# Gathers issued between the slot-sum steps, 20 dots a pick, and 112 candidates in the second top-16

### What is the reference?

```python
def chunk(xb):
    q = (xb @ w_q).reshape(PEER_CHUNK, PEER_HEADS, D_KEY)
    s1 = jnp.einsum('thc,hkc->thk', q[..., :D_HALF], keys1)     # 128 keys, 8 heads
    s2 = jnp.einsum('thc,hkc->thk', q[..., D_HALF:], keys2)
    v1, i1 = lax.top_k(s1, 16)
    v2, i2 = lax.top_k(s2, 16)
    cand = (v1[..., :, None] + v2[..., None, :]).reshape(.., 256)
    cand_idx = (i1[..., :, None] * 128 + i2[..., None, :]).reshape(.., 256)
    sc, j = lax.top_k(cand, 16)
    idx = jnp.take_along_axis(cand_idx, j, axis=-1)
    g = jax.nn.softmax(sc, axis=-1)
    act = gelu(einsum('thkd,td->thk', u[idx], xb))
    return einsum('thk,thkd->td', g * act, v[idx])
```

### Which lines change?

GpSimd calls `one_more` (one gather) after each step of `find_slots` for the four picks beside `u_part`. VectorE does two dots at each of the ten stages of these picks, 20 a pick for 14; then 15 lone dots for 5, and 33 in the scatter stretch for 55. The weights of tile 1 are made in the middle of the third pick instead of after it, those of tile 2 after ten lone dots instead of right after the fourth pick. The first transpose of slots comes after block 60 instead of 56. The second top-16 looks at 4 x 16 + 12 x 4 = 112 sums instead of 256, and the indices are worked out from the shorter numbering.

```diff
-DOTS_A_PICK = 14
-EXP_AFTER = [12, 40, 78]
-SL_AFTER = [56, 82]
+FULL_A, PART_B = 4, 4
+NCAND = FULL_A * TK + (TK - FULL_A) * PART_B
+DOTS_A_PICK = 20
+EXP_AFTER = [12, 42, 76]
+SL_AFTER = [60, 82]
-LONE_DOTS = 5
+LONE_DOTS = 15
+DOTS_TO_WEIGH = 10
 def dots_at(b):
-    return 2 if (b - SCATTER_FROM) % 4 == 1 else 1
+    return 0 if (b - SCATTER_FROM) % 4 == 3 else 1
...
-        def find_slots(layer, i, hh):
+        def find_slots(layer, i, hh, between=lambda: None):
...
                 steps.add(g.tensor_tensor(eq4, eq4, I16F[0:r, n % 2, half:8:2, :].unsqueeze(2).to_broadcast([r, 4, TK, TK]), ALU.mult))
+                between()
                 steps.wait()
                 for w in (8, 4, 2):
                     steps.add(g.tensor_tensor(eq[:, :, 0:w], eq[:, :, 0:w], eq[:, :, w:2 * w], ALU.add))
+                    between()
                     steps.wait()
...
+                else:
+                    ins.then_inc(slots_found, 1)
+                between()
...
+            def one_more():
+                if sent[0] == SLOTS // 2:
+                    g.wait_ge(idx_ready, 2 * layer + 2)
+                gather(layer, sent[0])
+                sent[0] += 1
             for p in range(4):
...
-                find_slots(layer, 1 + p // 2, p % 2)
+                while sent[0] < (p + 1) * DOTS_A_PICK + GRING:
+                    one_more()
+                find_slots(layer, 1 + p // 2, p % 2, one_more)
...
+            full = CAND[0:nr, :, 0:FULL_A * TK].rearrange("p h (a b) -> p h a b", b=TK)
+            part = CAND[0:nr, :, FULL_A * TK:NCAND].rearrange("p h (a b) -> p h a b", b=PART_B)
...
-            steps.add(v.tensor_scalar(JB[0:nr, :], J[0:nr, :], 15, None, ALU.bitwise_and))
+            steps.add(v.tensor_scalar(JB[0:nr, :], J[0:nr, :], 2, None, ALU.logical_shift_right))
...
-            steps.add(v.tensor_copy(JAF[0:nr, :], JA[0:nr, :]))
-            steps.add(v.tensor_copy(JBF[0:nr, :], JB[0:nr, :]))
+            steps.add(v.scalar_tensor_tensor(out=JAF[0:nr, :], in0=JB[0:nr, :], scalar=float(FULL_A * (TK - PART_B) // PART_B), in1=JA[0:nr, :],
+                                             op0=ALU.subtract, op1=ALU.max))
+            steps.wait()
+            steps.add(v.tensor_scalar(JSF[0:nr, :], JAF[0:nr, :], float(PART_B), float(FULL_A * (TK - PART_B)), ALU.mult, ALU.add))
+            steps.wait()
+            steps.add(v.scalar_tensor_tensor(out=JSF[0:nr, :], in0=JAF[0:nr, :], scalar=float(TK), in1=JSF[0:nr, :], op0=ALU.mult, op1=ALU.min))
+            steps.wait()
+            steps.add(v.tensor_tensor(JBF[0:nr, :], J[0:nr, :], JSF[0:nr, :], ALU.subtract))
...
-                    for _ in range(min(4, left[0])):
+                    if p == 2 and left[0] == DOTS_A_PICK // 2:
+                        weigh(layer, 1)
+                    for _ in range(2):
...
-                if p % 2 == 0:
-                    weigh(layer, p // 2)
-            weigh(layer, NT - 1)
+                if p == 0:
+                    weigh(layer, 0)
...
-            for _ in range(LONE_DOTS):
+            for n in range(LONE_DOTS):
+                if n == DOTS_TO_WEIGH:
+                    weigh(layer, NT - 1)
```

### What did one profiled run look like?

One profiled execution on the slowest core, in us unless ns is written; L12 is line 12 of the kernel. 1 busy time (PEld: TensorE's weight loads), 2 busy tenths in 40 slices (PEclk: granted clock), 3 DMA queues, 4 the chain that ended last, 5 costly groups with the idle time before them and its releaser, 6 DMA issues. The chain is left out here.

```text
span 2276.7 us, 31004 instructions
## 1 busy us (share of the span) xinstructions
PE 2143.9 (94%) x11999; PEld 1912.5 (84%) x11999; DVE 1297.8 (57%) x2887; ACT 519.0 (23%) x1509; POOL 751.9 (33%) x710
## 2 busy tenths in 40 slices
PE   7899999799999999998989999999869999999993
PEld 5559999799999999994545555999869999999993
DVE  1636477759885555543123233747776997554557
ACT  1401111139960000000112120121105993000000
POOL 2001555444343333420021000154554544333332
PEclk9999999899999999998989999999979999999997
DMA  6140788678889999984342115078867999999995
GB/s 213 75 169 1 271 318 324 258 290 309 296 323 410 409 409 409 408 317 148 130 169 83 56 75 203 1 271 334 333 226 291 348 330 363 409 409 409 409 409 196
DMA packets 180387, 615.06 MB, mean 270 GB/s; under 512 B 19860, under 2 KB 21908, under 8 KB 179984
## 3 DMA queue, kind: packets, MB, share of 16 engines
q1 hardware_dynamic: 101392, 327.75, 38.1%
q0 software_dynamic: 78848, 285.31, 33.2%
HBM read 608.77 MB, written 4.22 MB: 269 GB/s over the span
## 5 line engine op out<-in xcount | busy, mean ns | idle before, releaser
L835 PE MATMUL bank<-x_transposed,expert_rows 128*128 128x208 f32 (+1 forms) x4096 | 711.4, 334 | 0.0
L864 PE MATMUL bank<-act,expert_rows 128*128 128x208 f32 (+1 forms) x4096 | 693.6, 333 | 3.2 <-DVE act L1540 2.9
L864 PEld LDWEIGHTS bank<-act,expert_rows 128*128 128x128 f32 x4096 | 692.8, 190 | 3.8 <-DVE act L1540 3.2
L835 PEld LDWEIGHTS bank<-x_transposed,expert_rows 128*128 128x128 f32 x4096 | 692.8, 191 | 0.3 <-issue 0.2
L1492 DVE SCALAR_TENSOR_TENSOR x_nat<-gathered_rows,gather_w,x_nat 128x1024 f32<-128x1024 f32 x256 | 328.7, 1284 | 294.9 <-DMA gathered_rows<-peer_v,gather_idx 293.9
L1484 DVE CUSTOM_DVE_ANT_0 gathered_rows<-gathered_rows,x_nat 128x1024 f32<-128x1024 f32 x256 | 329.8, 1304 | 178.1 <-DMA gathered_rows<-peer_u,gather_idx 177.8
L648 POOL DMA_INDIRECT gathered_rows<-peer_u,gather_idx x256 | 292.1, 1141 | 388.8 <-DVE u_dot_x L1484 296.1
L648 POOL DMA_INDIRECT gathered_rows<-peer_v,gather_idx x256 | 244.5, 955 | 387.4 <-DVE x_nat L1492 363.5
L633 POOL TENSOR_TENSOR hit<-hit,top_idx_f 128x1024 f32<-128x1024 f32 (+2 forms) x24 | 58.4, 2434 | 448.4 <-DVE hit L1457 448.4
L1109 ACT ACTIVATE hot_b<-hot_b,slots_t 128x128 f32<-128x128 f32 x400 | 164.9, 482 | 3.3
L1020 ACT ACTIVATE ln_std<-ln_mean_var 128x1 f32<-128x1 f32 (+2 forms) x12 | 2.4, 204 | 706.5 <-DVE ln_mean_var L1280 706.5
(11 more groups left out here) (245 smaller groups left out, 1560.5 us busy)
## 6 DMA issues: line engine op xcount, KB each, us to landing
expert_rows<-peer_u_t SPq DMA_DIRECT2D x256, 512.0 KB, 6.1
expert_rows<-peer_v SPq DMA_DIRECT2D x256, 512.0 KB, 8.1
peer_w_q<-peer_w_q SPq DMA_DIRECT2D x8, 2048.0 KB, 18.0
fox_w_in<-fox_w_in SPq DMA_DIRECT2D x6, 2048.0 KB, 8.0
rg_w_in<-rg_w_in SPq DMA_DIRECT2D x4, 2048.0 KB, 17.5
rg_w_out<-rg_w_out SPq DMA_DIRECT2D x1, 4096.0 KB, 12.8
gathered_rows<-peer_u,gather_idx POOLq DMA_INDIRECT x256, 7.6
gathered_rows<-peer_v,gather_idx POOLq DMA_INDIRECT x256, 11.2
```

The lines of the kernel that those rows point to most:

```text
L835: last = pe.matmul(ps(name, 128, 0, TDS[layer]), lhsT=EXP[slot][:, c * 128:c * 128 + 128], rhs=XT[:, c, N0:N0 + TDS[layer]], start=c == 0, ...
L864: last = pe.matmul(ps(name, 128, 0, TDS[layer]), lhsT=EXP[slot][:, c * 128:c * 128 + 128], rhs=ACTS[:, b, 0:TDS[layer]], start=b == 0, sto ...
```

### What were the times without the change?

| what | value |
|---|---|
| median of three runs | 2279.53 us |
| profiled execution, its time and span | 2278.47 us, 2276.7 us |
| busy PE, VectorE, ScalarE, GpSimd | 2143.9, 1297.8, 519.0, 751.9 us |
| VectorE dots (L1484), 256 | 329.8 us busy, 1304 ns each, 178.1 us idle before them |
| VectorE row additions (L1492), 256 | 328.7 us busy, 1284 ns each, 294.9 us idle before them |
| PE busy, 400 to 500 us and 1600 to 1700 us | 85.63 us, 72.41 us |
| 800 to 900 us (v part, layer 0) | 42 GpSimd instructions, DMA share 1.03, 409 GB/s |
| 2000 to 2100 us (v part, layer 1) | 39 GpSimd instructions, DMA share 1.03, 409 GB/s |

### Did it help?

New time over old: 1.0025, so close to no change.

The changed kernel takes 2285.22 us (median of 8 runs, 2281.71 to 2287.83) against 2280.03 us before on the same chip (8 runs). The ratio is 1.0025, 95% interval 1.0014 to 1.0036: slower by a quarter of a per cent. 2264 us had been forecast, with a range of 2235 to 2290 us.

What follows compares the result with a forecast made beforehand. TensorE was taken to bound the kernel beside the picks except for slot waits, VectorE at the end. 2279.5 - 19 at the end + 5 of waits = 2265 us, rounded to 2264; range 2235 to 2290 us.

Steps and rivals of the forecast that it cites:

- The wait at block 56: First slot transpose: TensorE's waits of 14.4 and 27.6 us (layers 0, 1) go, partly moving to block 82.
- The size of the new waits: TensorE after block 82: some 15 us in layer 0, 32 to 38 in layer 1, together about 5 us more.
- The sums of the last slots: GpSimd after the fourth pick: interleaved sums and ten lone dots add 20 to 24 us for 16.
- Four picks: Beside the u part: gathers set the pace, about 54 us a pick with 20 dots, four ending near 230 us.
- The gain at the end: Layer 1's v part: no dots left, row additions fit beside it, TensorE sets the end, minus 19 us.
- The strongest way to slower: GpSimd's sums, chained to gathers, stretch picks to 62 us; TensorE waits 30 us more per layer: 2310 us; slower 0.19.
- The smaller top-16: VectorE in the picks: saves two or three us a pick on an engine that mostly waits for rows.

### Why was the prediction wrong?

**The main cause of the outcome.** The change puts more gathers and dots ahead of the slots of tile 2, which GpSimd sums last, and TensorE waits for these slots. They came 262.2 us after the start of the u part in layer 1, where they had come after 247.0 us. TensorE's waits grew from 42.0 to 73.1 us over the two layers, while the stretch from the v part to the end got 21.3 us shorter. With 16 dots a pick instead of 20, and the 16 dots left out done in the scatter stretch (from block 84 on), the waits were 13.9 us in all and the kernel took 2228.9 us instead of 2285.2 us.

**The wait at block 56 goes, and comes back at block 82.** This was forecast, and it holds: in layer 1 TensorE now passes the first transpose without a wait, is done with block 82 after 216.4 us (216 forecast), and stops there. But the forecast called the wait at block 56 one for slots. The trace of the kernel before has the slots of tile 1 ready 43 us earlier; what TensorE waited for was their weights, made after the third pick. Making them earlier removed the wait without bringing the slots of tile 2, the next limit, any nearer.

**The size of the new waits is the step that failed.** The forecast had 15 us in layer 0 and 32 to 38 us in layer 1, and entered 5 us more than before in the sum; its own terms give 47 to 53 us, which is 5 to 11 us above the 42.0 us. They measured 27.2 and 45.9 us, 31.1 us more. Two terms were too small:
- The sums of the last slots, with gathers between their steps and lone dots (those behind the fourth pick) on VectorE beside them, were to take 20 to 24 us in place of 16. They took 28.7 us in layer 1 and 29.7 us in layer 0. In that time GpSimd was full, with up to 1.8 us for the issue of one gather and the sum steps behind it. When the last sums ran in one go, with ten of the fifteen lone dots moved into the scatter stretch, they took 13.5 us, the two waits were 24.8 us shorter and the kernel took 2261.2 us.
- Four picks were to end near 230 us, in picks of 54 us; they ended at 233.5 us in layer 1, in picks of 55 to 57 us, and at 231.4 us in layer 0.

In layer 0 the forecast was also below its own terms: slots at 250 to 254 us, with block 82 done after 234.0 us, make 16 to 20 us and not 15.

**The gain at the end was right.** Forecast: no dots left at the start of the v part, TensorE sets the end, 19 us less. Measured: 21.3 us less, with the last norm of tile 0 starting 8.4 us before the last product ends. With 12 dots left again, and nothing else changed, the time rose by 22.3 us to 2307.5 us.

**The strongest way to slower was right in part.** It was that TensorE waits some 30 us more in each layer for 2310 us; the waits grew by 12.8 and 18.3 us instead. It named picks stretched to 62 us, and the picks stayed at 56 us; the stretch was in the sums behind the last one.

**The smaller top-16 was worth little here, as forecast, but it wasn't asked what it would be worth elsewhere.** Put alone into the kernel before, it gave 21 us (2259.5 us). With 256 candidates put back into the changed kernel the time was 2287.0 us, the same to 2 us. So the rest of the change, without the smaller top-16, costs 7.6 us by itself (2287.0 against 2279.4 us beside it), and it leaves the smaller top-16 nothing of its 21 us: in the longer picks VectorE waits for rows, and time saved on its own work becomes waiting.

**What stays open.** Why a dot taken out of a pick gives 2 us and not the 2.56 us of a gather in the v part was not tried by itself. Nor was it tried whether 14 or 18 dots a pick are better than 16, or what 16 dots a pick give together with last sums that run in one go. How much of the long last sums is the gathers' issues, and how much the dots beside them, was not separated.

### What carries over to other kernels?

Work that fills an engine's gaps isn't free where something downstream waits for that engine's next result: count what stands ahead of each result that the bounding engine needs, at every point where it asks, not only at the one where it waits today. When a wait is removed, work out at once when the next one is reached and whether its result is any earlier; here it was 15 us later. Read from the trace what ended each wait: two waits before the same kind of instruction were for weights in one kernel and for slots in the other. Split a change in parts that sit on different paths and time them alone: one part was worth 21 us alone and nothing beside the other, which put its work under a wait.

### What did the runs show of the hardware?

GpSimd's sum steps and gather issues and VectorE's dots slow each other. In the last sums of the changed kernel a gather issue takes 0.95 us in some places and 1.76 us in others, and VectorE's dots, 1.2 us elsewhere, take up to 3.9 us (rows of VectorE's timeline, then of GpSimd's):

```profile
1752.88 1.45 DVE L1503 CUSTOM_DVE_ANT_0 gathered_rows<-gathered_rows,x_nat 128x1024 f32<-128x1024 f32 x1 [1.75 <-DMA gathered_rows<-peer_u,gather_idx]
...
1756.11 3.93 DVE L1503 CUSTOM_DVE_ANT_0 gathered_rows<-gathered_rows,x_nat 128x1024 f32<-128x1024 f32 x1 [1.78 <-DMA gathered_rows<-peer_u,gather_idx]
...
1759.97 1.22 DVE L1503 CUSTOM_DVE_ANT_0 gathered_rows<-gathered_rows,x_nat 128x1024 f32<-128x1024 f32 x1
```

```profile
1751.86 0.95 POOL L657 DMA_INDIRECT gathered_rows<-peer_u,gather_idx  x1 [0.15 <-issue]
...
1753.40 1.76 POOL L657 DMA_INDIRECT gathered_rows<-peer_u,gather_idx  x1 [0.16 <-issue]
...
1756.61 2.35 POOL L638 TENSOR_TENSOR hit<-hit,top_idx_f 64x1024 f32<-64x1024 f32 x1
```

The issue of 0.95 us lies where VectorE is idle, the one of 1.76 us beside a dot. The long dot lies over GpSimd's product of 2.35 us, the next dot doesn't. Beside two other dots, at 1741.16 us, it was the same product that took longer, 3.25 us. Over all 256 dots the mean rose from 1304 to 1357 ns. The Trainium skill, "GPSIMD Engine Reference", section 8 (Key points), says that GpSimd shares its SBUF interfaces with VectorE and contends with VectorE instructions that have two inputs in SBUF. By that a dot, which reads two tiles, and a sum step hold each other up; this case's trace agrees, with 3.93 us against 1.22 us for a dot of the same shape, and 3.25 us against 2.35 us for the product.

VectorE's search instructions have a fixed part: from 256 to 112 elements a search of indices went from 418 to 268 ns, 36% less for 56% fewer elements. That is 1.04 ns for each of the 144 elements, and an estimate of 150 ns that does not depend on the length.
